# Adaptive-norm vectors of a streaming encoder step: weights moving, two condition columns stationary, four slices in four column groups of TensorE

## The chip, the cores and the metric

The kernel runs on one NeuronCore of a Trainium2 chip. The metric is the device time of one execution in microseconds; a run's time stands as the median of its executions. Line numbers are those of the kernel before (L797 is line 797), unless a sentence says that they are the changed kernel's.

## The reference

One inference step of a two-layer encoder over a prompt of 1024 tokens and a sample of 64 tokens, width 1024. What matters here is the first part of each layer:

```python
mod = jax.nn.silu(c) @ w_ada + b_ada
shift, scale, gate = jnp.split(mod, 3, axis=-1)
h = rms_norm(x, g_pre) * (1.0 + scale[:, None, :]) + shift[:, None, :]
q_a, k_a, v_a, gate_a, q_i, k_i, w_i, q_b, k_b, v_b, gate_b = split_cols(h @ w_in)
...
y = rms_norm(mixed @ w_out, g_post)
x = x + gate[:, None, :] * y
```

There are two condition vectors c of 1024 elements, one of the prompt and one of the sample. w_ada is 1024 x 3072 in f32 for each layer, 12.6 MB each. So `mod` is a product of a 2 x 1024 matrix with a 1024 x 3072 one. Between the two norms each layer has a sparse attention with a top-k search (the indexer), and a retention with four heads.

## The kernel before, in words

**Tiles and steps.** The tokens are nine tiles of 128: eight of the prompt and one (tile 8) of the sample. The columns of w_in and w_out are cut into ten chunks a layer: one for the indexer ("idx"), four for the retention heads ("ret"), one for the gate, two for attention, two for the output. A step is one chunk with one token tile: 180 steps in all, numbered by `step_of(l, c, t)`; steps 0 to 8 of layer 0 are idx, 9 to 44 ret, 45 to 53 gate. Each engine has its own program, written by hand, that loops `for i in range(-1, STEPS + 2)` and does in turn i the projection of step i + 1 (TensorE, `project`, in four quarters of 6 matmuls), the rotation of step i's rows (VectorE, `rope`, L1337 to L1358), the transposes of them (TensorE, L806, at the third quarter), and the later parts of steps i - 1 and i - 2 (L890, L894, L912, L921). "Step" below means such a turn of TensorE: turn i begins with the first projection matmul (L827) of step i + 1.

**Weights.** Each weight slice (128 rows of a chunk) is loaded by SP into the ring `w_raw`, split by ScalarE into a high part (L1018) and by GpSimd into the rest (L1224, semaphore `w_lo_ready`), and three matmuls take the two parts. The slices of the next chunk are loaded during this chunk's steps, one in each of the steps of tiles 0 to 7 and none in that of tile 8 (`weight_slice`). Turn i of ScalarE begins with the split of the slice that belongs to step i + 1.

**The adaptive-norm vectors.** w_ada of both layers is 96 slices of 128 rows x 512 columns. (l, grp, k) is layer, group of 512 columns and slice of the 1024 rows.

- `ADA_FIRST` (layer 0, groups 0 to 3: shift and scale) runs ahead of everything: 32 slices through nine buffers in `score`, each one matmul with the two condition columns (`silu_c`) stationary and the slice moving (L932), into four PSUM banks. ScalarE copies each bank's two rows (L1163), TensorE transposes them (L938), VectorE adds the bias and makes `pre_shift` and `pre_scale` (L1620, L1637).
- `ADA_LATER` (the other 64 slices) rides along with the retention steps of layer 0: `ADA_QUOTA` gives two to each step from 9 on, one behind the first and one behind the second quarter of the projection. Here each slice is four matmuls with 128 x 128 of the weights stationary and the two condition columns moving (L797), all accumulating in one bank, `spare`. They share the ring `w_raw` (`RAWS` = 3 places) with the weight slices; the order of the loads is `raw_items`, for each step its weight slice and then its ada slices. SP waits for a place to come free: for `ada_used` if it held an ada slice, for `w_lo_ready` if it held a weight slice (`load_raw`, L623 to L636). When all 64 are through, VectorE makes the rest of the vectors in seven operations.

An f32 matmul is two records in the trace, each with its own load of stationary columns.

**VectorE in the retention steps.** Beside the rotation and the retention's own work it carries the top-k search: passes that count scores over a threshold (L1418), 6.3 in each step of layer 0 and 5.9 in layer 1 (`QUOTAS`).

**What orders the work.** Each engine takes its instructions in program order and waits for semaphores; SP's queue of DMAs too. Transposes go through a ring of two banks (`turns`), taken in the order of the list `TURNS`.

Of the kernel before, what the change touches and what calls it, by code (L numbers as in the profile page):

```python
# [29 lines left out]
ALU = mybir.AluOpType  # L30
# [180 lines left out]
def att_slot(i, q):  # L211
# [7 lines left out]
    if kind(j - 1) == "att":  # L219
# [20 lines left out]
ADA_END = max(g for g in range(STEPS) if len(ada_slices(g)))  # L240
# [22 lines left out]
def plan_units():  # L263
# [4 lines left out]
    for i in range(-1, STEPS + 2):  # L268
        j = i - 1
        t = lct(j)[2]  # L270
        for q in range(QUARTERS):
# [30 lines left out]
RAWS = 3  # L302
# [70 lines left out]
def build(nc, x_prompt, x_sample, cache_k_a, cache_v_a, cache_kidx_a, state_s_b, c_prompt, c_sample,  # L373
# [4 lines left out]
    with ExitStack() as ctx:  # L378
# [26 lines left out]
        cols = sb("cols", [P, 4, NHB])  # L405
# [5 lines left out]
        vec_rows = sb("vec_rows", [P, P])  # L411
        vec = sb("vec", [P, P])
        silu_c = sb("silu_c", [P, 2 * KT])
# [49 lines left out]
        ada_rows = [U[0:2, 4096 + 512 * grp:4608 + 512 * grp] for grp in range(3)] + [turned[0:2, 0, 0:512]]  # L463
# [27 lines left out]
        ada_used = sem("ada_used")  # L491
        ada_rows_ready = sem("ada_rows_ready")
# [299 lines left out]
        def _(pe):  # L792
            def ada(bank_, l, grp, k, src, a, first, col0):

                for q in range(4):
                    j = grp * 4 + q - col0
                    ins = nc.tensor.matmul(bank_[:, 2 * j:2 * j + 2], src[:, q * P:(q + 1) * P],  # L797
                                           silu_c[:, k:2 * KT:KT], start=(first and q == 0), stop=False,
                                           skip_group_check=True)
                ins.then_inc(ada_used, 1)  # L800
# [129 lines left out]
            for a, (l, grp, k) in enumerate(ADA_FIRST):  # L930
                pe.wait_ge(ada_landed[a % ADAS], 16 * (a // ADAS + 1))
                nc.tensor.matmul(ada_banks[grp][0:2, :], silu_c[:, k:2 * KT:KT], ada_raw[:, a % ADAS, :],  # L932
                                 start=(k == 0), stop=(k == KT - 1)).then_inc(ada_used, 1)
            for grp in range(4):
                pe.wait_ge(ada_rows_ready, grp + 1)
                for q in range(4):
                    j = 4 * grp + q
                    ins = nc.tensor.transpose(out_bank[:, 2 * j:2 * j + 2], ada_rows[grp][:, q * P:(q + 1) * P],  # L938
                                              ident[0:2, 0:2])
# [10 lines left out]
            for i in range(-1, STEPS + 2):  # L950
                for q in range(QUARTERS):
                    if i + 1 < STEPS:
                        project(i + 1, q)
                    for a in ada_slices(i + 1)[q:q + 1]:
                        l, grp, k = ADA_LATER[a]
                        n = RAW_AT[("ada", a)]
                        if a == 0:
                            pe.wait_ge(x_squared, 2 * NT)
                        pe.wait_ge(raw_landed[n % RAWS], raw_value(n))
                        ada(spare, l, grp, k, w_raw[:, n % RAWS, :], a, a == 0, 16 if l == 0 else -8)  # L960
# [34 lines left out]
        def _(act):  # L995
            nv_rows = 2 * KT + DEPTH * 40
            turns.wait_full(act, "vec")
            nc.scalar.activation(silu_c[:], turns.bank("vec")[:, 0:2 * KT], ACT.Silu)
# [162 lines left out]
            for grp in range(4):  # L1161
                act.wait_ge(ada_used, len(ADA_FIRST) - 4 + grp + 1)
                nc.scalar.activation(ada_rows[grp], ada_banks[grp][0:2, :], ACT.Copy).then_inc(ada_rows_ready, 1)  # L1163
# [4 lines left out]
            for i in range(-1, STEPS + 2):  # L1168
# [5 lines left out]
                for q in range(QUARTERS):  # L1174
# [42 lines left out]
        def _(pool):  # L1217
# [34 lines left out]

            nc.gpsimd.memset(minus_half[:], -0.5).then_inc(consts_set, 1)
# [24 lines left out]
        def _(dve):  # L1278
# [342 lines left out]

            relu_count = [0]
# [20 lines left out]
            for i in range(-1, STEPS + 2):  # L1643
# [5 lines left out]
                if roots_input(i) is not None:  # L1649
                    unit = mean_squares(roots_input(i) + 1, 1, 2)  # L1650
                j = i - 1
# [51 lines left out]
                if i + 1 == ADA_END:  # L1703

                    dve.wait_ge(ada_used, len(ADA_FIRST) + 1 + len(ADA_LATER))
                    fence()
                    do(modulate(0, spare, 0, 2, post_gate))
                    do(modulate(1, spare, KT, 0, pre_shift))
                    do(modulate(1, spare, 2 * KT, 1, pre_scale))
                    do(modulate(1, spare, 3 * KT, 2, post_gate))  # L1710
                    fence()
                    do(nc.vector.scalar_tensor_tensor(pre_scale[:, 1], pre_scale[:, 1], 1.0, both(column(1, 1)),
                                                      ALU.add, ALU.mult))
                    do(nc.vector.tensor_tensor(post_gate[:, 0], post_gate[:, 0], both(column(0, 2)), ALU.mult))
                    signal(nc.vector.tensor_tensor(post_gate[:, 1], post_gate[:, 1], both(column(1, 2)), ALU.mult),
                           mods_ready, 2)
# [11 lines left out]
def decay_columns():  # L1728


    out = np.zeros((P, 4, NHB))
# [33 lines left out]
```

## Time and profile before

| | |
|---|---|
| median of 3 runs | 1709.49 us (1709.17 to 1709.5) |
| profiled execution | 1708.63 us |
| its span | 1706.9 us |
| TensorE, matmuls | 1539.2 us busy, 90% |
| TensorE, loads of stationary columns | 1317.7 us, 77% |
| VectorE | 1204.3 us, 71% |
| ScalarE | 647.3 us, 38% |
| GpSimd | 318.3 us, 19% |
| mean granted clock of TensorE | 0.965 |

The profile names engines PE (TensorE matmuls), PEld (its loads), DVE (VectorE), ACT (ScalarE), POOL (GpSimd) and SP. The busy share is a mean over stages that differ: the first 41 us with the 32 slices, the idx steps to 165 us, the retention steps of layer 0 to about 440 us, gate and attention, and layer 1 from about 900 us on, with its retention steps between 1020 and 1300 us.

### The profile page before, as it was taken

How to read it: one execution, taken by the hardware profiler on the slowest of the kernel's cores; microseconds unless marked ns; L12 is line 12 of the kernel's file. 1: busy time of each engine (PE TensorE's matmuls, PEld its weight loads, DVE VectorE, ACT ScalarE, POOL GpSimd, SP SyncE). 2: the span in 40 equal slices, each digit the busy share in tenths (PEclk: the TensorE clock that was granted, in tenths of full speed). 3: DMA queues.
4: the chain of work that ended last, by engine and by line, in shares of the span. 5: the costliest groups of instructions: out<-in, count | busy, mean ns of one | idle time of the engine just before them, and what ended most of it. 6: DMA issues, size and time to landing. Idle time of an engine off the chain costs nothing. (4 is left out here: it accounts for less than half of the span.)

```text
span 1706.9 us, 25816 instructions
## 1 busy us (share of the span) xinstructions
PE 1539.2 (90%) x8715; PEld 1317.7 (77%) x8715; DVE 1204.3 (71%) x3116; ACT 647.3 (38%) x1596; POOL 318.3 (19%) x277
## 2 busy tenths in 40 slices
PE   7769999999898999999975899998899799999997
PEld 1658888888678988888855777767678688988886
DVE  0687999999886655542366889999999765565224
ACT  2544222222215555554333442222321355555421
POOL 1541121222131001001134212212222100110100
PEclk9889999999999999999987999999999899999999
DMA  8202333332121112123233110111113111211224
GB/s 312 86 22 67 103 99 93 107 98 82 49 79 38 34 32 64 42 74 107 74 111 85 30 40 24 52 44 43 51 26 95 33 46 28 61 49 55 98 71 159
DMA packets 125193, 122.13 MB, mean 72 GB/s; under 512 B 33256, under 2 KB 94024, under 8 KB 125064
## 3 DMA queue, kind: packets, MB, share of 16 engines
q1 hardware_dynamic: 125064, 120.49, 23.7%
q8 instruction: 71, 1.16, 0.3%
q14 instruction: 58, 0.48, 0.1%
HBM read 93.54 MB, written 26.90 MB: 71 GB/s over the span
## 5 line engine op out<-in xcount | busy, mean ns | idle before, releaser
L827 PE MATMUL proj<-w_hi,h_hi 128*128 128x512 f32 (+2 forms) x1440 | 582.0, 404 | 1.1 <-POOL h_lo L1230 1.1
L829 PE MATMUL proj<-w_hi,h_lo 128*128 128x512 f32 (+2 forms) x1440 | 546.3, 379 | 0.0
L828 PE MATMUL proj<-w_lo,h_hi 128*128 128x512 f32 (+2 forms) x1440 | 544.4, 378 | 0.0
L1224 POOL TENSOR_TENSOR w_lo<-w_raw,w_hi 128x512 fp32r<-128x512 f32 (+2 forms) x160 | 205.1, 1282 | 929.2 <-ACT w_hi L1018 929.2
L1418 DVE TENSOR_SCALAR_CACHE_REDUCE U<-score,cand 128x384 bf16<-128x384 f32 x434 | 363.6, 883 | 2.2
L829 PEld LDWEIGHTS proj<-w_hi,h_lo 128*128 128x128 f32 x1440 | 277.8, 193 | 42.4
L827 PEld LDWEIGHTS proj<-w_hi,h_hi 128*128 128x128 f32 x1440 | 280.4, 195 | 32.6 <-POOL h_lo L1230 1.5
L828 PEld LDWEIGHTS proj<-w_lo,h_hi 128*128 128x128 f32 x1440 | 279.9, 194 | 31.9
L1123 ACT ACTIVATE U<-turn 128x512 f32<-128x512 f32 (+3 forms) x208 | 100.8, 487 | 156.8 <-PE turn L806 106.8
L870 PE MATMUL out_bank<-U 128*128 128x64 f32 x1248 | 156.5, 270 | 3.9 <-ACT U L1123 3.9
L806 PE MATMUL turn<-ident,U 128*128 128x128 f32 x768 | 130.7, 289 | 30.7 <-DVE U L1576 13.2
L1528 DVE CUSTOM_DVE_ANT_0 U<-logit,score 128x512 f32<-128x512 f32 (+3 forms) x144 | 84.6, 588 | 104.1 <-PE logit L843 93.6
L870 PEld LDWEIGHTS out_bank<-U 128*128 128x128 f32 x1248 | 151.5, 192 | 4.9 <-ACT U L1123 4.6
L806 PEld LDWEIGHTS turn<-ident,U 128*128 128x128 f32 x768 | 98.5, 148 | 60.8 <-issue 41.9
L1142 ACT ACTIVATE U<-U,neg_max 128x128 f32<-128x128 f32 (+7 forms) x144 | 108.8, 756 | 54.6 <-DVE neg_max L1532 52.7
L1087 ACT ACTIVATE U<-turn 128x256 f32<-128x256 f32 x72 | 27.7, 385 | 268.5 <-PE turn L806 268.5
L842 PE MATMUL logit<-keys_hi,q_hl 128*128 128x512 f32 (+4 forms) x296 | 112.5, 380 | 18.0 <-ACT U L1134 12.7
L806 PE MATMUL turn<-ident,turned 128*128 128x128 f32 x414 | 73.7, 293 | 52.9 <-DVE turned L1356 34.4
L806 PEld LDWEIGHTS turn<-ident,turned 128*128 128x128 f32 x414 | 51.4, 151 | 77.6 <-DVE turned L1356 37.6
L1241 POOL TENSOR_TENSOR rstd<-means,minus_half 128x3 f32<-128x3 f32 (+2 forms) x52 | 40.6, 780 | 369.5 <-DVE means L1503 202.2
L1018 ACT ACTIVATE w_hi<-w_raw 128x512 fp32r<-128x512 f32 (+2 forms) x160 | 95.1, 594 | 33.0 <-DMA w_raw<-in_w_in_dram 18.7
L843 PE MATMUL logit<-keys_lo,q_hl 128*128 128x512 f32 (+4 forms) x296 | 105.7, 361 | 0.0
(124 smaller groups left out, 1894.4 us busy)
## 6 DMA issues: line engine op xcount, KB each, us to landing
w_raw<-in_w_in_dram SPq DMA_DIRECT2D x80, 256.0 KB, 3.0
w_raw<-in_w_ada_dram SPq DMA_DIRECT2D x64, 256.0 KB, 3.0
score<-mixed_dram SPq DMA_DIRECT2D x36, 256.0 KB, 2.9
U<-in_x_prompt_dram SPq DMA_DIRECT2D x16, 512.0 KB, 4.1
score<-in_w_ada_dram SPq DMA_DIRECT2D x32, 256.0 KB, 4.5
w_raw<-in_w_out_dram SPq DMA_DIRECT2D x32, 256.0 KB, 3.5
mixed_dram<-U SPq DMA_DIRECT2D x24, 192.0 KB, 2.1
gates_dram<-U SPq DMA_DIRECT2D x18, 256.0 KB, 2.0
```

Source lines behind the costliest of these rows:

```text
L806: ins = nc.tensor.transpose(turns.bank(key)[:, n * P:(n + 1) * P], piece, ident[:])
L827: nc.tensor.matmul(out, h_hi[:, k, tile], hi, start=(k == 0), stop=False)
L828: nc.tensor.matmul(out, h_hi[:, k, tile], lo, start=False, stop=False)
L829: ins = nc.tensor.matmul(out, h_lo[:, k, tile], hi, start=False, stop=(k == KT - 1))
L842: nc.tensor.matmul(dst, q_hl[:, s, h, :], keys_hi[:, k0 + a:k0 + a + m], start=True, stop=False)
L843: logits.filled(nc.tensor.matmul(dst, q_hl[:, s, h, :], keys_lo[:, k0 + a:k0 + a + m], start=False, stop=True), key)
L870: ins = nc.tensor.matmul(out_bank[:, h * HD:(h + 1) * HD], probsT[:, slot, b * P:(b + 1) * P], v, start=(kb == 0), stop=(kb == nblk - 1))
L1018: nc.scalar.activation(w_hi[:, s % WS, 0:w], w_raw[:, n % RAWS, 0:w], ACT.Copy).then_inc(w_hi_ready, 1)
L1123: turns.take(nc.scalar.activation(probsT[:, u % PTS, 0:m], turns.bank(key)[:, 0:m], ACT.Copy), key)
L1142: nc.scalar.activation(probs[n % 3][:, 0:w], probs[n % 3][:, 0:w], ACT.Exp, bias=neg_max[:, n % 4:n % 4 + 1], scale=ATT_SCALE, accum_out=r ...
L1224: nc.gpsimd.tensor_tensor(w_lo[:, s % WS, 0:w], w_raw[:, n % RAWS, 0:w], w_hi[:, s % WS, 0:w].bitcast(F32), ALU.subtract).then_inc(w_lo_re ...
L1418: ins = nc.vector.tensor_scalar(found[:, n % 2, 0:valid_keys(t)], s, cand[:, j:j + 1].bitcast(F32) if b else 0.0, extra(j), ALU.is_ge, ALU ...
```

## The change

- A slice, in both places, is one f32 matmul with 32 stationary columns (the two of `silu_c`, and 30 of zeros) and 512 moving. Slice (grp, k) writes the 32 partitions at `32 * ((grp + k) % 4)` of its bank, so that slices one behind another go to different column groups of TensorE.
- `ADA_LATER` is ordered by group. `ADA_QUOTA` gives four slices to every second step from step 10 on (the last is step 40), all behind the second quarter of the projection, after a wait for all four. One group is two such quads.
- When a group is through, ScalarE copies the whole bank `spare` (128 partitions) to `ada_row`; TensorE adds the four column groups and turns the row in four f32 matmuls with 128 x 128 of the row stationary and a selector of two columns moving (`ada_columns`), into a bank of `turns`; VectorE adds the bias (`modulate_group`). `ADA_FIRST` is landed by the same `ada_columns`.
- `RAWS` is 4. `vec_rows`, `vec` and `silu_c` move into the free end of `U`.

```diff
-ADA_LATER = [(0, grp, k) for k in range(KT) for grp in (4, 5)] + \
-            [(l, grp, k) for l in range(1, DEPTH) for k in range(KT) for grp in range(6)]
-ADA_QUOTA = {step_of(0, RET0, 0) + n: 2 for n in range(NHB * NT)}
+ADA_GROUPS = [(0, 4), (0, 5)] + [(l, grp) for l in range(1, DEPTH) for grp in range(6)]
+ADA_LATER = [(l, grp, k) for l, grp in ADA_GROUPS for k in range(KT)]
+ADA_QUOTA = {step_of(0, RET0, 1) + 2 * n: 4 for n in range(NHB * NT // 2 - 1)}
...
+def ada_group(i):
+
+    ends = [a for a in ada_slices(i) if a % KT == KT - 1]
+    return ends[0] // KT if ends else None
...
-RAWS = 3
+RAWS = 4
...
+            def ada(bank_, grp, k, src):
+
+                at = 32 * ((grp + k) % 4)
+                nc.tensor.matmul(bank_[at:at + 32, :], silu_c[:, k, :], src, start=(k < 4), stop=(k >= 4),
+                                 skip_group_check=True).then_inc(ada_used, 1)
+
+            def ada_columns(out, row):
 
                 for q in range(4):
+                    ins = nc.tensor.matmul(out[:, 2 * q:2 * q + 2], row[:, q * P:(q + 1) * P], cols[:, 4, 0:2],
+                                           start=True, stop=True, skip_group_check=True)
+                return ins
...
                 for q in range(QUARTERS):
                     if i + 1 < STEPS:
                         project(i + 1, q)
...
+                    if q == 1:
+                        for a in ada_slices(i + 1):
+                            n = RAW_AT[("ada", a)]
+                            pe.wait_ge(raw_landed[n % RAWS], raw_value(n))
+                        for a in ada_slices(i + 1):
+                            l, grp, k = ADA_LATER[a]
+                            if a == 0:
+                                pe.wait_ge(x_squared, 2 * NT)
+                            if k == 0 and a:
+                                pe.wait_ge(ada_copied, a // KT)
+                            ada(spare, grp, k, w_raw[:, RAW_AT[("ada", a)] % RAWS, :])
+                    if q == 0 and 0 <= i < STEPS and ada_group(i) is not None:
+                        n = ada_group(i)
+                        turns.wait_free(pe, ("ada", n))
+                        pe.wait_ge(ada_copied, n + 1)
+                        turns.filled(ada_columns(turns.bank(("ada", n))[:, 0:8], ada_row), ("ada", n))
...
+                if i + 1 < STEPS and ada_group(i + 1) is not None:
+                    n = ada_group(i + 1)
+                    act.wait_ge(ada_used, len(ADA_FIRST) + 1 + (n + 1) * KT)
+                    if n:
+                        turns.wait_full(act, ("ada", n - 1))
+                    nc.scalar.activation(ada_row, spare[:], ACT.Copy).then_inc(ada_copied, 1)
                 if i + 1 < STEPS:
                     take_projection(i + 1)
...
+                if 0 <= i < STEPS and ada_group(i) is not None:
+                    modulate_group(ada_group(i))
```

TensorE, turn 11 of its loop, from the projection's last matmul of the first quarter to behind its second quarter; proj is the projection's bank, L912 the retention's output of two steps back, L890 and L894 its scores. Before:

```order
L829 MATMUL proj<-w_hi,h_lo 128x512
L797 MATMUL spare<-silu_c,w_raw 128x2 [waits raw_landed2]
L797 MATMUL spare<-silu_c,w_raw 128x2 x3
L912 MATMUL out_bank<-rows,U 128x128 [waits logit_taken0,out_taken]
L827 MATMUL proj<-w_hi,h_hi 128x512 [waits w_lo_ready]
L828 MATMUL proj<-w_lo,h_hi 128x512
L829 MATMUL proj<-w_hi,h_lo 128x512
L827 MATMUL proj<-w_hi,h_hi 128x512 [waits w_lo_ready]
L828 MATMUL proj<-w_lo,h_hi 128x512
L829 MATMUL proj<-w_hi,h_lo 128x512
L797 MATMUL spare<-silu_c,w_raw 128x2 [waits raw_landed0]
L797 MATMUL spare<-silu_c,w_raw 128x2 x3
```

The same place in the changed kernel (lines are its own; L840 to L842 is the projection, L925 was L912, L903 was L890):

```order
L842 MATMUL proj<-w_hi,h_lo 128x512
L925 MATMUL out_bank<-rows,U 128x128 [waits logit_taken0,out_taken]
L840 MATMUL proj<-w_hi,h_hi 128x512 [waits w_lo_ready]
L841 MATMUL proj<-w_lo,h_hi 128x512
L842 MATMUL proj<-w_hi,h_lo 128x512
L840 MATMUL proj<-w_hi,h_hi 128x512 [waits w_lo_ready]
L841 MATMUL proj<-w_lo,h_hi 128x512
L842 MATMUL proj<-w_hi,h_lo 128x512
L805 MATMUL spare<-w_raw,U 32x512 [waits raw_landed2,raw_landed3,raw_landed1,raw_landed0]
L805 MATMUL spare<-w_raw,U 32x512 x3
L903 MATMUL logit<-U 128x128 [waits logit_taken0,turn_taken1]
```

The two slices of four small matmuls are gone; four slices of one matmul each stand behind the second quarter, behind one wait for all four places of the ring, and every second step has none.

SP, the loads into w_raw for the first retention steps (L631 a weight slice, L623 ada slices, L690 a store of a rotated key). Before:

```order
L631 DMA w_raw<-in_w_in_dram 128x4x128 [waits w_lo_ready]
L623 DMA w_raw<-in_w_ada_dram 128x512 [waits ada_used] x2
L690 DMA out_dram<-turned 64x64 [waits rope_done]
L631 DMA w_raw<-in_w_in_dram 128x4x128 [waits w_lo_ready]
L623 DMA w_raw<-in_w_ada_dram 128x512 [waits ada_used] x2
```

In the changed kernel (L640 a weight slice, L632 ada slices, L699 the store):

```order
L640 DMA w_raw<-in_w_in_dram 128x4x128 [waits w_lo_ready]
L632 DMA w_raw<-in_w_ada_dram 128x512 [waits w_lo_ready] x4
L699 DMA out_dram<-turned 64x64 [waits rope_done]
L640 DMA w_raw<-in_w_in_dram 128x4x128 [waits ada_used] x2
L632 DMA w_raw<-in_w_ada_dram 128x512 [waits ada_used] x2
L632 DMA w_raw<-in_w_ada_dram 128x512 [waits w_lo_ready] x2
```

The last two ada slices of a quad now wait for `w_lo_ready`: the third takes the place of the weight slice of the step before, the fourth that of the weight slice loaded just ahead of its own quad.

## Rows read from the trace of the kernel before

**Rows 1.** The page, busy time, share of the span and instructions
```profile
PE 1539.2 (90%) x8715; PEld 1317.7 (77%) x8715; DVE 1204.3 (71%) x3116; ACT 647.3 (38%) x1596; POOL 318.3 (19%) x277
```

**Rows 2.** Stretches: length, busy time of each engine, granted clock, DMA share, GB/s
```profile
220.00:260.00 40.00, 40.00 (x235) 34.79 (x234) 38.67 (x109) 11.12 (x30) 10.05 (x9) 1.00 0.34 100
...
1060.00:1100.00 40.00, 36.53 (x180) 28.40 (x178) 38.71 (x111) 11.47 (x31) 11.01 (x10) 1.00 0.21 55
...
80.00:100.00 20.00, 14.44 (x82) 12.69 (x80) 18.63 (x37) 10.30 (x25) 11.27 (x9) 0.91 0.17 43
...
20.00:36.00 16.00, 16.00 (x39) 3.19 (x38) 0.00 (x0) 2.36 (x5) 5.01 (x6) 1.00 1.06 385
```

**Rows 3.** Waits of VectorE from 166 to 412 us: total, times, longest
```profile
DVE by_cos L1337 <- ACT rows L1050: 0.4, 2, 0.3
```

**Rows 4.** Groups of TensorE by form: busy us, mean ns, idle before
```profile
L797 PE MATMUL spare<-silu_c,w_raw 128*128 128x2 f32 x512 | 60.6, 240 | 0.0
```

**Rows 5.** Timeline of TensorE, turns 39 and 40: start us, us
```profile
407.10 0.40 PE L827 MATMUL proj<-w_hi,h_hi 128*128 128x512 f32 x1
...
408.48 0.95 PE L797 MATMUL spare<-silu_c,w_raw 128*128 128x2 f32 x8
409.29 0.47 PE L912 MATMUL out_bank<-rows,U 128*128 128x128 f32 x2
...
411.20 0.95 PE L797 MATMUL spare<-silu_c,w_raw 128*128 128x2 f32 x8
...
415.52 0.40 PE L827 MATMUL proj<-w_hi,h_hi 128*128 128x512 f32 x1
...
416.90 0.38 PE L912 MATMUL out_bank<-rows,U 128*128 128x128 f32 x2
...
422.34 0.40 PE L827 MATMUL proj<-w_hi,h_hi 128*128 128x512 f32 x1
```

**Rows 6.** Timelines of turn 38: its first matmul, split, lowering, next load
```profile
398.88 0.40 PE L827 MATMUL proj<-w_hi,h_hi 128*128 128x512 f32 x1
...
399.63 0.64 ACT L1018 ACTIVATE w_hi<-w_raw 128x512 fp32r<-128x512 f32 x1
...
400.34 1.27 POOL L1224 TENSOR_TENSOR w_lo<-w_raw,w_hi 128x512 fp32r<-128x512 f32 x1 [1.17 <-ACT w_hi L1018]
...
401.63 0.33 SPq L633 DMA_DIRECT2D w_raw<-in_w_in_dram  x1
```

**Rows 7.** Line 623, all 64 loads of ada slices, from issue to landing
```profile
DMA to landing us min/median/max: 2.5/3.0/4.9
```

**Rows 8.** Timeline of VectorE: the rotations of steps 11 and 41 begin
```profile
173.03 0.43 DVE L1337 TENSOR_TENSOR by_cos<-rows,cos_b 128x256 f32<-128x256 f32 x1
...
426.94 0.42 DVE L1337 TENSOR_TENSOR by_cos<-rows,cos_b 128x256 f32<-128x256 f32 x1
```

**Rows 9.** Timelines of turn 9: place free after lowering; slice behind the second quarter
```profile
158.93 0.39 SPq L631 DMA_DIRECT2D w_raw<-in_w_in_dram  x1
...
159.38 0.95 PE L797 MATMUL spare<-silu_c,w_raw 128*128 128x2 f32 x8
```

**Rows 10.** Timelines of the start, and two kinds of DMA issues
```profile
11.46 3.51 PE L932 MATMUL proj<-score,silu_c 128*2 128x512 f32 x4 [4.00 <-DMA score<-in_w_ada_dram]
14.81 1.88 PE L932 MATMUL logit<-score,silu_c 128*2 128x512 f32 x4
16.53 1.88 PE L932 MATMUL proj<-score,silu_c 128*2 128x512 f32 x4
...
40.76 0.59 ACT L1163 ACTIVATE turned<-logit 2x512 f32<-2x512 f32 x1 [0.27 <-PE logit L932]
...
41.91 0.18 DVE L1620 TENSOR_TENSOR pre_shift<-out_bank,vec 128x16 f32<-128x16 f32 x1 [27.76 <-PE out_bank L938]
...
score<-in_w_ada_dram SPq DMA_DIRECT2D x32, 256.0 KB, 4.5
...
w_raw<-in_w_in_dram SPq DMA_DIRECT2D x8, 162.0 KB, 4.0
```

More of the change, by code:

```diff
@@ L239 @@
 assert sum(ADA_QUOTA.values()) >= len(ADA_LATER)
-ADA_END = max(g for g in range(STEPS) if len(ada_slices(g)))
+def ada_group(i):
+    ends = [a for a in ada_slices(i) if a % KT == KT - 1]
+    return ends[0] // KT if ends else None
 def weight_slice(g):
@@ L270, in plan_units @@
         t = lct(j)[2]
+        if 0 <= i < STEPS and ada_group(i) is not None:
+            turns.append(("ada", ada_group(i)))
         for q in range(QUARTERS):
@@ L462, in build @@
         y0 = score[:, 0:SCORE_COLS].rearrange("p (t n) -> p t n", t=NT)
-        ada_rows = [U[0:2, 4096 + 512 * grp:4608 + 512 * grp] for grp in range(3)] + [turned[0:2, 0, 0:512]]
+        ada_rows = [U[:, 4096 + 512 * grp:4608 + 512 * grp] for grp in range(3)] + [turned[:, 0, 0:512]]
+        ada_row = U[:, 5120:5632]
+        vec_rows = vec = U[:, 5632:5760]
+        silu_c = U[:, 5760:6016].rearrange("p (k n) -> p k n", n=32)
         ada_raw = score[:, 0:SCORE_COLS].rearrange("p (t n) -> p t n", t=ADAS)
@@ L491, in build @@
         ada_used = sem("ada_used")
+        ada_zeroed = sem("ada_zeroed")
+        ada_copied = sem("ada_copied")
         ada_rows_ready = sem("ada_rows_ready")
@@ L931, in _ @@
                 pe.wait_ge(ada_landed[a % ADAS], 16 * (a // ADAS + 1))
-                nc.tensor.matmul(ada_banks[grp][0:2, :], silu_c[:, k:2 * KT:KT], ada_raw[:, a % ADAS, :],
-                                 start=(k == 0), stop=(k == KT - 1)).then_inc(ada_used, 1)
+                ada(ada_banks[grp], grp, k, ada_raw[:, a % ADAS, :])
             for grp in range(4):
                 pe.wait_ge(ada_rows_ready, grp + 1)
[L936 to L939, printed above, removed]
+                ins = ada_columns(out_bank[:, 8 * grp:8 * grp + 8], ada_rows[grp])
             ins.then_inc(ada_used, 1)
@@ L953, in _ @@
                         project(i + 1, q)
[L954 to L960, printed above, removed]
+                    if q == 1:
[14 more added lines that the diff above has]
+                        turns.filled(ada_columns(turns.bank(("ada", n))[:, 0:8], ada_row), ("ada", n))
                     if q == 0:
@@ L1620, in modulate, with modulate_group @@
                 return nc.vector.tensor_tensor(dst[:, l], sums, both(column(l, 0)[:, what * KT:(what + 1) * KT, :]), ALU.add)
+            def modulate_group(n):
+                l, grp = ADA_GROUPS[n]
+                what, k = grp // 2, grp % 2 * 4
+                key = ("ada", n)
+                dst = (pre_shift, pre_scale, post_gate)[what][:, l, k:k + 4, :]
+                bias = column(l, 0)[:, what * KT + k:what * KT + k + 4, :].to_broadcast([P, 4, 2])
+                turns.wait_full(dve, key)
+                take(turns, nc.vector.tensor_tensor(dst, turns.bank(key)[:, 0:8].rearrange("p (k s) -> p k s", s=2),
+                                                    bias, ALU.add), key)
             relu_count = [0]
@@ L1728, in decay_columns @@
 def decay_columns():
-    out = np.zeros((P, 4, NHB))
+    out = np.zeros((P, 5, NHB))
+    out[0::32, 4, 0] = 1.0
+    out[1::32, 4, 1] = 1.0
     i = np.arange(P)
```

41 lines of the change are left out of this document (15 added, 26 removed).

## The prediction

> **What bounds the kernel now.** I read the page first: TensorE is busy for 90% of the span [rows 1], so it looks like the only bound. The table of stretches corrects that. In layer 0's retention steps, where all 64 later slices of the adaptive-norm weights are multiplied, TensorE is busy for 40.00 of 40 us and VectorE for 38.67. In layer 1's retention steps, with the same work but no slices, VectorE has the same 38.71 while TensorE has 36.53 [rows 2]. The waits say the rest: from 166 to 412 us VectorE waits 0.4 us in all [rows 3]; what is missing to 40 us are the gaps between its own instructions. So in layer 0 two engines run at their limit side by side. VectorE began the rotation of step 11 at 173.03 us and that of step 41 at 426.94: 253.9 us for 30 steps, 8.46 each, **16.9 us a pair**, without waiting [rows 8]. Taking work off TensorE there gives nothing by itself; only what precedes 173 us, and any new wait, can show in the time.
>
> A step's work on TensorE: from 407.10 to 415.52 it took 8.42 us with two slices [rows 5]. A slice is eight records (512 records for 64 slices, [rows 4]), 0.81 us from 408.48 to 409.29, and the matmul behind it is recorded with 0.47 us, against 0.38 at 416.90 where none is ahead: 0.08 more. Two slices are 1.8 us and a step without them 6.64 (the next one took 6.82, with a short wait in it). To the end of its second quarter such a step takes 411.20 - 407.10 - 0.89 = 3.2 us, and from behind the second slice to the next step 415.52 - 412.01 = 3.5.
>
> **The change part by part.** Times below are against the profiled execution (1708.63 us, span 1706.9); the median of the runs is 0.9 us above it.
>
> 1. *What four slices cost now.* One f32 matmul with two columns stationary and 512 moving is two records, and two slices (four records) take 16.53 - 14.81 = 1.72 us: 0.43 a record, 0.86 a slice [rows 10]. That is the new form's length too, no shorter than the old 0.81. All gain rests on different column groups running side by side, which no row of this trace shows. Bounds for a quad: nothing side by side, 8 x 0.43 + 0.15 for entering and leaving = 3.6 us; everything side by side, 2 x 0.43 + 0.15 = 1.0, since the two records of one matmul use the same columns. If matmuls start in program order, and the second record of a group must follow its first by 0.43, then the next group's first can start only with it: 5 x 0.43 + 0.15 = **2.3 us**, which I take. On paper the quads save 64 x 0.89 - 16 x 2.3 = 20 us of TensorE.
>
> 2. *The start.* The DMA moves 385 GB/s from 20 to 36 us [rows 2], and TensorE works its 32 slices off without idle. At 0.43 to 0.53 us each they no longer hold it up; the DMA does. Behind the first slice (11.46 us) come 31 slices of 256 KB and 8 weight slices of 162 KB, 9.4 MB or 24.6 us: the last lands at 36.0. Add 0.9 for its matmul, 0.8 for the copy by ScalarE (0.59 [rows 10], the three before it paced by the landings), and four f32 matmuls of the old slice's form, 0.8 + 0.1: 38.6, where the copy of now starts at 40.76 and VectorE goes on at 41.91, 0.2 behind the last transpose. **-3.0 us**; between 0 (DMA slower) and -3.5.
>
> 3. *Steps 8 to 10.* Six slices leave TensorE's path: -5.3 us. The first quad comes in step 9, behind its second quarter, at 159.38 - 0.81 = 158.6 us of the old clock. It waits for all four slices, and here the buffers matter. The ring w_raw has four places and the order of loads is weight slice, four ada slices, weight slice: the fourth ada slice takes the place of the weight slice just ahead, which GpSimd must have lowered. That slice is split only at the head of the very step in which the quad stands. In step 9 the place came free at 158.93 [rows 9]; 2.9 us of landing [rows 7] gives 161.9: a stall of 3.3 us. -5.3 + 2.3 + 3.3 = **+0.3 us**.
>
> 4. *The fifteen pairs from step 11 to 40.* In each pair the quad's step repeats this chain. Counted from its first projection matmul at 398.88: ScalarE splits at 399.63, GpSimd starts at 400.34 and the place is free at 401.63, 2.75 us in [rows 6]. It starts from the end of the projection before, which TensorE itself makes, so a TensorE that is faster elsewhere doesn't shorten it. Landing 2.8 and 0.1 to start: the quad begins at 5.65 where the work ahead ends at 3.2, a **stall of 2.4 us**. The step is 5.65 + 2.3 + 3.5 = 11.45. The other step is 6.64, and in every second pair four matmuls of 0.2 turn the landed row: +0.45 on average. The pair: **18.5 us**, against VectorE's 16.9. Fourteen pairs are so; in one (token tile 8, no weight slice) the place is free early and TensorE needs 16.1. Sum 14 x 18.5 + 16.1 = 275.5 for what took 253.9: **+21.7 us**. Bounds by the landing (2.5 to 3.0 us): -4 and +3; by the quad: below.
>
> 5. *Edits at nothing.* ScalarE's eight copies (0.6 us) stand behind the quad and ahead of the projection's end, on an engine busy for 11 of 40 us; without that cover 5 us. VectorE's eight additions replace four; each waits for the landed row 2.4 us into a step and holds that step's rotation back 1.5 us, 1.4 us before TensorE asks for it. If VectorE were the bound, they would cost 1 us in all. SP's queue waits longer in the fourth slice's place; behind it stand a rotated key's or a state's store, which nobody needs. GpSimd's clearing at the start is hidden by the first DMAs.
>
> Sum: -3.0 + 0.3 + 21.7 = +19.0; from the median 1709.5, **1728 us**.
>
> **The rivals.**
>
> - *Everything side by side* (the quad 1.0 us). For it: the groups write different partitions. Against: two records of one matmul share columns. Pair 17.2, just over VectorE's 16.9: 14 x 17.2 + 14.8 = 255.6, +1.7; start -3.0; steps 8 to 10: -1.0. Sum -2, with 1 us for VectorE's additions: **1708 us**, no change.
> - *More side by side than I take* (1.45 us). The rows show only the 0.43 us of one record after another; from 2.3 to 1.45 in 16 quads are 14 us less: **1715 us**. The Trainium skill (TensorE: Matmul & The Clock Gate, Part 3) has three column groups 2.38 times as fast as one after the other; the estimate for eight records by it is this 1.45. No run here shows it yet.
> - *Nothing side by side* (3.6 us). The start stays TensorE's, +0.5 for the longer turning; steps 8 to 10 +1.6; pairs of 19.8, 14 x 19.8 + 17.4 = 294.6, +40.7. Sum +43: **1752 us**. For it: the two loads of stationary columns lie between the matmuls in program order, and no row shows matmuls overlapping.
> - *The fourth slice is there in time, faster.* Place: its landing in a quad's step. Stall and quad together may take 16.9 - 13.3 - 0.45 = 3.1 us until TensorE's pair passes VectorE's, so with a quad of 2.3 it decides at a stall of 0.8, a landing 4.0 us into the step. Then VectorE sets the pairs as before, and -3.0 - 5.3 + 2.3 + 1 = -5: **1704 us**. Against it: the chain of rows 6 and the landing, 5.6 us.
> - *The clock falls.* In the index steps, busy for 14.44 of 20 us with waits in between, TensorE was granted 0.91 of its full 2.4 GHz, that is 18% of the time at 1.2 GHz; in layer 1, busy at 36.53 of 40, the clock stayed at 1.00 [rows 2]. The new pairs are busy for 16.1 of 18.5, between the two. At 0.91, 3.3 us of a pair run at half speed, 1.7 us more, of which a third falls ahead of the stall: 15 x 1.1 = 17, **1745 us**. The Trainium skill (TensorE: Matmul & The Clock Gate, HAM oscillation) warns of this very pattern, a wait for a DMA between every group of matmuls.
>
> **How the numbers follow.** My forecast 0.42, the clock 0.07, nothing side by side 0.15, the quad of 1.45 us 0.08, everything side by side 0.10, the fourth slice in time 0.18. About 0.2% (3.4 us) is what a measurement can tell. Faster 0.18; same 0.10; slower 0.72. The forecast's own range is 1722 to 1734. The range reaches from the faster rival to the clock's with its bound, 1703 to 1748, and leaves out only the serial case.
>
> **What would show it.** Right: quads of about 2.3 us with starts 0.43 apart; ahead of the quads waits for w_raw's DMA of 2 to 3 us, some 15 of them, none in the step of tile 8; VectorE idle by 1 to 2 us a pair where it now has none; VectorE's first step of norm vectors near 38.9. Wrong: no such waits (then I misread the ring); quads of 1 or of 3.6 us; a granted clock under 1.00 between 170 and 430 us.

## The result, and the profile after

The changed kernel takes 1724.65 us (median of four runs, 1717.26 to 1726.59), the kernel before 1709.33 beside it: a ratio of 1.0089, 95% interval 1.0070 to 1.0108. It is slower by about 15 us. The forecast was 1728, with 1703 to 1748 as range and slower as the likeliest sign. The profiled execution is the quickest of the four: 1717.26 us, span 1715.5.

The page, busy time of each engine:

```profile
PE 1514.1 (88%) x8411; PEld 1274.1 (74%) x8411; DVE 1203.9 (70%) x3120; ACT 652.3 (38%) x1604; POOL 318.0 (19%) x278
```

The stretches that answer to [rows 2], with the same columns:

```profile
220.00:260.00 40.00, 35.24 (x173) 27.10 (x173) 36.44 (x100) 9.76 (x26) 7.89 (x7) 0.91 0.31 88
1060.00:1100.00 40.00, 36.28 (x178) 28.28 (x177) 38.65 (x114) 11.46 (x32) 9.74 (x9) 1.00 0.14 35
...
20.00:36.00 16.00, 15.59 (x42) 2.74 (x40) 0.00 (x0) 3.17 (x7) 4.63 (x6) 1.00 1.06 387
```

TensorE lost 25 us of busy time over the span, and the kernel is slower all the same. In layer 0's retention steps neither engine is full now: TensorE is busy for 35.24 of 40 us, VectorE for 36.44 where it was 38.67, and the granted clock is 0.91 where it was 1.00. Layer 1, without slices, is as it was. So look for a new wait and for the clock.

Waits of TensorE from 150 to 430 us (total, times, longest):

```profile
PE spare L805 <- DMA w_raw<-in_w_ada_dram: 37.2, 15, 3.3
```

Waits of VectorE from 166 to 430 us; before there was 0.4 us [rows 3]:

```profile
DVE U L1496 <- PE logit L903: 6.6, 7, 2.2
DVE post_gate L1657 <- PE turn L811: 5.7, 3, 2.5
DVE by_cos L1364 <- ACT rows L1070: 3.0, 3, 1.2
DVE pre_scale L1657 <- PE turn L811: 2.9, 2, 1.5
DVE pre_shift L1657 <- PE turn L811: 0.7, 1, 0.7
```

The timeline of TensorE: two of the quads (four slices, eight records), and what follows the second:

```profile
174.78 1.06 PE L805 MATMUL spare<-w_raw,U 128*32 128x512 f32 x8 [2.39 <-DMA w_raw<-in_w_ada_dram]
175.78 0.49 PE L903 MATMUL logit<-U 128*128 128x128 f32 x2
...
192.61 1.06 PE L805 MATMUL spare<-w_raw,U 128*32 128x512 f32 x8 [2.41 <-DMA w_raw<-in_w_ada_dram]
...
194.12 0.77 PE L840 MATMUL proj<-w_hi,h_hi 128*128 128x512 f32 x1
194.69 0.63 PE L841 MATMUL proj<-w_lo,h_hi 128*128 128x512 f32 x1
...
198.03 0.39 PE L840 MATMUL proj<-w_hi,h_hi 128*128 128x512 f32 x1
```

Three things are to be seen. The wait ahead of a quad is 2.4 us, as worked out. The quad itself is 1.0 us (175.78 - 174.78), not 2.3. And within two us of the second wait the projection's matmuls take 0.63 us instead of 0.39 for some 3.4 us: TensorE was granted 1.2 GHz there instead of 2.4. Before, the granted clock is 1.00 in all stretches of 20 us from 150 to 450.

VectorE begins the rotations of steps 11 and 41, the answer to [rows 8]:

```profile
171.81 0.47 DVE L1364 TENSOR_TENSOR by_cos<-rows,cos_b 128x256 f32<-128x256 f32 x1
...
443.00 0.42 DVE L1364 TENSOR_TENSOR by_cos<-rows,cos_b 128x256 f32<-128x256 f32 x1
```

271.2 us for what took 253.9: +17.3, where +21.7 was forecast. Step 11 begins 1.2 us earlier than before (171.81 against 173.03), so step 41 begins 16.1 us later. At the end of the span only 8.6 remain in this execution. Behind step 41 no slice is left and of the change only the ring's fourth place still acts. By the mean granted clock (0.961 of 1715.5 us, of which 28 us at half speed belong to the steps above, against 0.965 of 1706.9) TensorE stood at 1.2 GHz, twice the missing share of the span, for some 106 us elsewhere, before for some 119; by this estimate the difference is worth up to 6.5 of the 7.5 us.

The start, the answer to [rows 10], timelines of TensorE and then of VectorE:

```profile
35.39 1.71 PE L805 MATMUL logit<-score,U 128*32 128x512 f32 x4
37.03 2.84 PE L811 MATMUL out_bank<-cols,U 128*128 128x2 f32 x24
39.74 1.22 PE L811 MATMUL out_bank<-cols,turned 128*128 128x2 f32 x8
...
41.07 0.17 DVE L1647 TENSOR_TENSOR pre_shift<-out_bank,U 128x16 f32<-128x16 f32 x1 [27.24 <-PE out_bank L811]
```

The last slices are multiplied at 35.4 to 36.5, as forecast, but sixteen column matmuls (32 records) stand between them and VectorE, 3.9 us of TensorE. VectorE goes on 0.84 us earlier than before, not 3.0.

### The profile page after: what moved, and what is told of

Same layout as the page of the kernel before. It is cut to its first block and busy times, and to the rows that moved or that the text cites. A ratio compares the mean times of both kernels' runs of the same rounds, so it can differ in the third digit from the quotient of the medians.

```text
span 1715.5 us, 25267 instructions
## 1 busy us (share of the span) xinstructions
PE 1514.1 (88%) x8411; PEld 1274.1 (74%) x8411; DVE 1203.9 (70%) x3120; ACT 652.3 (38%) x1604; POOL 318.0 (19%) x278
## 5 line engine op out<-in xcount | busy, mean ns | idle before, releaser
L840 PE MATMUL proj<-w_hi,h_hi 128*128 128x512 f32 (+2 forms) x1440 | 585.1, 406 | 1.0 <-POOL h_lo L1256 1.0
L842 PE MATMUL proj<-w_hi,h_lo 128*128 128x512 f32 (+2 forms) x1440 | 546.1, 379 | 0.0
L842 PEld LDWEIGHTS proj<-w_hi,h_lo 128*128 128x128 f32 x1440 | 278.5, 193 | 43.1
L840 PEld LDWEIGHTS proj<-w_hi,h_hi 128*128 128x128 f32 x1440 | 281.9, 196 | 33.0 <-POOL h_lo L1256 1.6
L855 PE MATMUL logit<-keys_hi,q_hl 128*128 128x512 f32 (+4 forms) x296 | 110.7, 374 | 16.3 <-ACT U L1154 12.2
L1038 ACT ACTIVATE w_hi<-w_raw 128x512 fp32r<-128x512 f32 (+2 forms) x160 | 95.2, 595 | 30.5 <-DMA w_raw<-in_w_in_dram 17.6
```

The source lines that it names most:

```text
L840: nc.tensor.matmul(out, h_hi[:, k, tile], hi, start=(k == 0), stop=False)
L842: ins = nc.tensor.matmul(out, h_lo[:, k, tile], hi, start=False, stop=(k == KT - 1))
L855: nc.tensor.matmul(dst, q_hl[:, s, h, :], keys_hi[:, k0 + a:k0 + a + m], start=True, stop=False)
L1038: nc.scalar.activation(w_hi[:, s % WS, 0:w], w_raw[:, n % RAWS, 0:w], ACT.Copy).then_inc(w_hi_ready, 1)
```

## The experiments

The theory after the result: the wait for the fourth slice (its place in the ring comes free only by the split at the head of the same step) costs TensorE 2.4 us in each pair of steps, and such waits make the granted clock fall, which costs more time behind them. The rivals: the column-group matmuls themselves lower the clock; the quads are quick for a reason other than their groups; the start's gain is elsewhere.

**The changed kernel again**, no edit.

> The changed kernel once more, as a partner for the three beside it and for a second profile. Both theories expect about 1724 us (1717 to 1727), the wait of TensorE for the fourth slice 15 times at 2.4 us and once at 3.3, and four slices in 1.0 us. The theory that the stalls make the granted clock fall expects falls between 150 and 430 us again, not of the same number and not at the same places, each right behind a stall; the theory that the falls of the first profile were chance expects the clock near 1.00 there.

Measured: 1722.57 us (1717.5 to 1726.1), ratio 1.0091 [1.0055, 1.0126]. 15 waits for slices between 150 and 450 us, 35.9 us in all. The clock fell at other places (0.98, 0.92 and 0.91 in the stretches 150:240, 240:330 and 330:430 us, against 0.94, 0.94 and 0.97 in the first profile), and the thirty steps took 274.9 us instead of 271.2. The falls are no chance of one profile; their places and number are.

**The quad behind the fourth quarter.**

```diff
-                    if q == 1:
+                    if q == 3:
                         for a in ada_slices(i + 1):
```

> The four slices stand behind the step's fourth quarter instead of its second, nothing else. Stall theory: TensorE comes to them 6.6 us into the step, the fourth slice has landed at 5.65, so the 15 waits of 2.4 us go; a pair of steps is VectorE's 16.9 us or less (with 1.0 us of slices for four times 0.9 it may be a little less), the granted clock stays at 1.00 between 170 and 430 us, and step 41 is again some 254 us behind step 11: 1703 to 1709 us. Rival (the matmuls in column groups themselves make the clock fall, or cost elsewhere): the waits go, but falls stay behind the slices, and the time comes down by 3 us or less, 1720 to 1724 us.

Measured: 1696.63 us, ratio 0.9945 [0.9925, 0.9964], about 26 us under the changed kernel beside it and 8 under the kernel before. Waits of TensorE from 150 to 430 us:

```profile
PE turn L819 <- DVE turned L1385: 15.4, 21, 1.3
PE out_bank L925 <- DVE U L1496: 4.1, 6, 1.8
```

No wait for a slice is left; TensorE waits for VectorE instead. The clock is 1.00 in every stretch of 20 us from 150 to 450, with the same quads of 1.0 us in it. So the column groups don't lower the clock. The thirty steps took 251.6 us. The time is 6 us under the low end of what the stall theory expected. Some 5 us of that are the level of these runs (the kernel before beside them has 1704.4, where the expectation was made from 1709.3), but the thirty steps are 2 us shorter than its 254 too, so it lacked something.

**The quad behind the third quarter.**

```diff
-                    if q == 1:
+                    if q == 2:
                         for a in ada_slices(i + 1):
```

> The four slices stand behind the third quarter. Stall theory: TensorE comes to them about 5.0 us into the step, so each wait is about 0.6 us instead of 2.4; the pair of steps is then VectorE's, 16.9 us: 1704 to 1711 us, within 3 us of the kernel with them behind the fourth quarter. Rival (any wait for a slice makes the clock fall, however short): falls stay, 1712 to 1720 us.

Measured: 1689.57 us, ratio 0.9906 [0.9882, 0.9930], better than the kernel before by 15 us and than the changed one by 33. Waits of TensorE from 150 to 430 us:

```profile
PE spare L805 <- DMA w_raw<-in_w_ada_dram: 11.3, 12, 1.9
PE turn L819 <- DVE turned L1385: 4.6, 9, 1.0
PE out_bank L925 <- DVE U L1496: 3.8, 5, 1.8
```

And its stretches (length, TensorE busy, granted clock, DMA share, GB/s):

```profile
150.00:240.00 90.00, 83.51 (x445) 1.00 0.36 105
240.00:330.00 90.00, 84.28 (x442) 1.00 0.35 103
330.00:430.00 100.00, 92.47 (x482) 1.00 0.28 85
```

Waits of 0.9 us on average (the longest 1.9) don't lower the clock where 2.4 us did, and the thirty steps took 244.25 us (167.00 to 411.25), 16.3 a pair. That is less than the 16.9 which I had taken for VectorE's bound: the surprise that a later experiment explains.

**One column group for all.**

```diff
-                at = 32 * ((grp + k) % 4)
+                at = 32 * (grp % 4) if bank_ is spare else 32 * ((grp + k) % 4)
```

> All eight slices of a later group of 512 go through one and the same group of 32 columns, so that no two of them can stand side by side (the sums of the eight overwrite one another by halves, so the later norm vectors are wrong). Side-by-side theory: four slices take 8 records of 0.43 us, 3.5 us instead of 1.0, and with the wait unchanged a pair of steps goes from 16.8 to about 19.3: 14 times 2.5 is 35 us more than the changed kernel, some 1757 us. Rival (the four slices are quick for another reason, and the column groups are not needed): 1.0 us again, and no change from 1724.

Measured: 1757.0 us (two runs), ratio 1.0292 [1.0219, 1.0364]. A quad at full clock, from TensorE's timeline:

```profile
202.00 3.59 PE L805 MATMUL spare<-w_raw,U 128*32 128x512 f32 x8 [2.29 <-DMA w_raw<-in_w_ada_dram]
```

Eight records one behind the other are 8 x 0.43 = 3.4 us, recorded to the end 3.6; over four groups they are 1.0. The expected 35 us came to 34 (1757.0 against 1722.6), the serial bound of the prediction's step 1 is measured, and the groups are what makes the quad quick.

**The wait kept, the matmuls made small.** This leaves out all but 32 of the 512 columns of each later slice's product.

```diff
-                            ada(spare, grp, k, w_raw[:, RAW_AT[("ada", a)] % RAWS, :])
+                            at = 32 * ((grp + k) % 4)
+                            nc.tensor.matmul(spare[at:at + 32, 0:32], silu_c[:, k, :],
+                                             w_raw[:, RAW_AT[("ada", a)] % RAWS, 0:32], start=(k < 4), stop=(k >= 4),
+                                             skip_group_check=True).then_inc(ada_used, 1)
```

> The waits for the slices stay, but each of the later matmuls moves only 32 columns instead of 512 (most of the product is left out, the later norm vectors are wrong). Stall theory: the 15 waits of 2.4 us stay, the slices take 0.1 to 0.3 us instead of 1.0, and the granted clock still falls behind some of the stalls between 150 and 430 us: about 12 us under the changed kernel, 1710 to 1717. Rival (the matmuls in column groups make the clock fall): the clock stays at 1.00 there, with the waits as before, and the time is lower by the falls too, 1700 to 1706.

Measured: 1711.03 us (eight runs, 1699.2 to 1713.7), ratio 1.0016 [0.9998, 1.0033]. A quad, and the stretches:

```profile
173.00 0.34 PE L974 MATMUL spare<-w_raw,U 128*32 128x32 f32 x8 [2.36 <-DMA w_raw<-in_w_ada_dram]
```

```profile
150.00:240.00 90.00, 75.81 (x411) 0.98 0.32 95
240.00:330.00 90.00, 80.00 (x437) 0.96 0.36 107
330.00:430.00 100.00, 87.82 (x474) 0.97 0.29 88
```

The 15 waits are there (35.5 us) and the clock still falls (some 17 us at half speed by these rows), with next to nothing in the column groups. Together with the two moved quads this settles that the waits make the clock fall and the groups don't. The profiled execution (span 1697.4) is the quickest of eight and doesn't stand for the median.

What these edits don't separate is the length of a single wait from the sum of TensorE's idle time: moving the quad lessens both. A stretch of the kernel before, in the attention steps, speaks against the sum alone. TensorE is busy for 97% of it, more than in the kernel with the quad behind the fourth quarter (its row from 290 to 310 us stands last), and yet its clock falls (0.69 from 600 to 605 us), just behind its longest wait:

```profile
600.00:650.00 50.00, 48.55 (x348) 46.35 (x349) 26.68 (x76) 25.85 (x62) 4.41 (x3) 0.97 0.14 40
PE turn L806 <- DVE q_hl L1374: 2.6, 3, 2.0
...
290.00:310.00 20.00, 17.35 (x90) 12.12 (x90) 19.39 (x57) 5.40 (x15) 4.45 (x4) 1.00 0.32 92
```

That wait of 2.0 us is hardly longer than the 1.9 us which passed without a fall behind the third quarter, so no limit can be read from these runs.

**The kernel before, with the split later.** In the kernel with the quad behind the third quarter VectorE's rotations were shorter. The rows of groups, first of the kernel before (173.03 to 426.94 us), then of that kernel (167 to 411.25):

```profile
L1337 DVE TENSOR_TENSOR by_cos<-rows,cos_b 128x256 f32<-128x256 f32 x31 | 21.3, 688 | 0.5 <-ACT rows L1050 0.4
```

```profile
L1364 DVE TENSOR_TENSOR by_cos<-rows,cos_b 128x256 f32<-128x256 f32 x30 | 13.5, 451 | 0.0
```

In the kernel before, twelve operations of the rotation (L1337 and L1358) between 160 and 430 us take 1.0 to 1.5 us instead of 0.42, and each of the twelve lies over GpSimd's lowering of a weight slice (1.3 us, also with two inputs from SBUF) by 0.7 to 1.2 us. One of them:

```profile
199.03 1.17 DVE L1337 TENSOR_TENSOR by_cos<-rows,cos_b 128x256 f32<-128x256 f32 x1
...
198.66 1.26 POOL L1224 TENSOR_TENSOR w_lo<-w_raw,w_hi 128x512 fp32r<-128x512 f32 x1 [1.66 <-ACT w_hi L1018]
```

That could have been the bound of the kernel before, and a gain without any column group:

```diff
-                if i + 1 < STEPS:
-                    if weight_slice(i + 1) is not None:
-                        split_weights(weight_slice(i + 1))
                 for q in range(QUARTERS):
                     if q == 0:
                         late(i - 2)
+                        if i + 1 < STEPS and weight_slice(i + 1) is not None:
+                            split_weights(weight_slice(i + 1))
```

> The kernel before, with one edit: ScalarE splits the step's weight slice behind the step's late part instead of ahead of it, some 2 us later, so that GpSimd's 1.3 us of splitting no longer lies over VectorE's rotation (14 of some 70 of those operations take 1.3 us instead of 0.43 between 170 and 430 us). If VectorE with that lengthening bounds the pair of steps, the time between its rotations of steps 11 and 41 falls from 253.9 us towards 245 and the total to 1695 to 1702 us, and column groups are not needed for that part of the gain. Rival (TensorE bounds the pair of the kernel before, and only the change's shorter ada work lets VectorE run free): the long operations go, VectorE waits for TensorE instead, and the time stays within 2 us of the kernel before.

Measured: 1710.5 us, ratio 1.0018 [1.0001, 1.0035]. Its group of rotations:

```profile
L1336 DVE TENSOR_TENSOR by_cos<-rows,cos_b 128x256 f32<-128x256 f32 x31 | 13.1, 423 | 1.4 <-ACT rows L1050 0.9
```

VectorE's busy time in the thirty steps fell from 245.1 to 238.7 us, and the steps took 254.3 us against 253.9. The rival holds: relieving VectorE alone gives nothing, because TensorE sets the pair. VectorE's 38.67 of 40 us [rows 2] was partly time spent lying over GpSimd. Freed, it waits for TensorE (5.7 us for the matmuls of L890).

Relieving TensorE alone gives little too. In the kernel with the quad behind the fourth quarter some rotations still lie over GpSimd, and VectorE, which waits for only 0.6 us there, takes 251.6 us for the thirty steps. Its stretch and its group of rotations:

```profile
169.90:421.52 251.62, 233.38 (x1214) 174.53 (x1213) 242.89 (x691) 69.28 (x186) 53.66 (x47) 1.00 0.33 99
L1364 DVE TENSOR_TENSOR by_cos<-rows,cos_b 128x256 f32<-128x256 f32 x30 | 15.7, 523 | 0.0
```

Behind the third quarter nearly all of these overlaps are gone as well, and the steps take 244.25. That explains the surprise of that kernel: the gain takes both, TensorE relieved and the rotations clear of GpSimd.

**The start, three ways.** First the old start in the changed kernel, then in the one with the quad behind the third quarter (which was run twice more as partner, 1692.21 us and 0.9924 [0.9897, 0.9950], then 1692.68 and 0.9933 [0.9914, 0.9952]). The core of both edits:

```diff
-                ada(ada_banks[grp], grp, k, ada_raw[:, a % ADAS, :])
+                nc.tensor.matmul(ada_banks[grp][0:2, :], silu_c[:, k, 0:2], ada_raw[:, a % ADAS, :],
+                                 start=(k == 0), stop=(k == KT - 1)).then_inc(ada_used, 1)
...
-                ins = ada_columns(out_bank[:, 8 * grp:8 * grp + 8], ada_rows[grp])
+                for q in range(4):
+                    j = 4 * grp + q
+                    ins = nc.tensor.transpose(out_bank[:, 2 * j:2 * j + 2], ada_rows[grp][0:2, q * P:(q + 1) * P],
+                                              ident[0:2, 0:2])
```

> The start is that of the kernel before (two stationary columns in each of the first 32 matmuls, copies of two rows, sixteen transposes), the rest is the changed kernel. If the new start's matmuls that add the column groups eat most of what it saves, as the profile says (VectorE goes on at 41.07 us against 41.91), the time is 0.8 us above the changed kernel (0 to 2). Rival, the term as predicted: the start saves 3.0 us, and the time is 3 us above the changed kernel.

> As its partner, with the start of the kernel before (two stationary columns, two copied rows, sixteen transposes). Reading so far: the new start is worth 0.8 us, so the first modulation comes about 0.8 us later behind the last slice and the total is 0 to 2 us above its partner's. Rival, the term as predicted (3.0 us): 3 us above.

Measured: in the changed kernel 1727.62 us, ratio 1.0142 [1.0103, 1.0181], 5 above its partner; in the other 1699.96, ratio 0.9963 [0.9947, 0.9980], 7 above its partner. From the first slice's matmul to VectorE's first modulation the four profiles with the old start took 30.4 to 31.3 us, the eight with the new one and in the same load order 29.2 to 30.5: **1.1 us** on average. The rest of the 5 and 7 us isn't at the start: at step 41's rotation the second kernel is 2.6 us ahead of its partner (414.21 against 416.81), at its end 8.9 behind. It loses nothing in layer 1's retention steps, where both have the clock at 1.00, and most where the clock falls in both, for longer in this kernel (0.94 against 0.96 from 1200 to 1340 us, 0.98 against 0.99 from there to 1680). Whether the old start makes the clock stay low for longer or chance does is open. So neither side of these expectations held in the total.

Then the loads group by group, so that the first three groups could be copied and turned under the loads:

```diff
-ADA_FIRST = [(0, grp, k) for k in range(KT) for grp in range(4)]
+ADA_FIRST = [(0, grp, k) for grp in range(4) for k in range(KT)]
...
-            for grp in range(4):
-                pe.wait_ge(ada_rows_ready, grp + 1)
-                ins = ada_columns(out_bank[:, 8 * grp:8 * grp + 8], ada_rows[grp])
+                if k == 2 and grp or a == len(ADA_FIRST) - 1:
+                    g = grp - 1 if k == 2 else grp
+                    pe.wait_ge(ada_rows_ready, g + 1)
+                    ins = ada_columns(out_bank[:, 8 * g:8 * g + 8], ada_rows[g])
...
-                act.wait_ge(ada_used, len(ADA_FIRST) - 4 + grp + 1)
+                act.wait_ge(ada_used, KT * (grp + 1))
```

> The slices behind the third quarter once more, as the partner of the next kernel on the same chip. Both theories expect 0.990 to 0.994 of the kernel before, and a clock of 1.00 between 170 and 430 us.

> As the kernel beside it, and the first 32 slices are loaded group by group, so that the copies and the twelve column matmuls of the first three groups stand under the loads and only the last group's four come behind the last slice. If twelve times 0.24 us is what the start's term missed, VectorE's first modulation comes 2.9 us earlier than beside it (38.0 to 39.5 instead of 40.8 to 42.8), and the time is 2 to 3 us lower. Rival (something else ends the wait there, the last slice's landing or the copy in front of it, or the hidden turns behind it): VectorE goes on less than 1 us earlier, and the time is the same within 1 us.

Measured: 1700.06 us, ratio 0.9955 [0.9940, 0.9970], 8 above its partner. ScalarE's timeline and TensorE's show why:

```profile
28.80 0.47 ACT L1039 ACTIVATE w_hi<-w_raw 128x324 fp32r<-128x324 f32 x1 [1.25 <-DMA w_raw<-in_w_in_dram]
29.18 0.58 ACT L1184 ACTIVATE U<-proj 128x512 f32<-128x512 f32 x1
```

```profile
29.81 1.87 PE L811 MATMUL out_bank<-cols,U 128*128 128x2 f32 x8 [8.22 <-ACT U L1184]
```

The copy stands behind eight splits in ScalarE's order, TensorE waited 8.2 us for it, and the ring of nine loads stood behind TensorE. I had read neither queue. The next edit put the three turnings behind slices 26, 28 and 30:

```diff
-                if k == 2 and grp or a == len(ADA_FIRST) - 1:
-                    g = grp - 1 if k == 2 else grp
+                if a in (26, 28, 30, 31):
+                    g = (26, 28, 30, 31).index(a)
```

> The slices behind the third quarter, as the partner of the two kernels beside it on this chip: 0.990 to 0.995 of the kernel before.

> As its partner, with the first 32 slices loaded group by group, and the first three groups' column matmuls behind the slices 26, 28 and 30, when ScalarE has split all eight weight slices and can copy (28.8 us in the traces so far), so that nothing holds the ring of nine loads. If twelve times 0.24 us is what the start's term missed and the attempt before failed by the copy's place in ScalarE's order alone, no wait of 8 us stands in the start, the column matmuls behind the last slice are four, VectorE's first modulation comes at 38 to 40 us instead of 40.8 to 42.8, and the total is 2 to 3 us under its partner's. Rival (the later steps absorb it, or the loads in this order are slower): the total is within 1 us of its partner's.

Measured: 1692.42 us, ratio 0.9936 [0.9912, 0.9960]; its partner has 0.9933 [0.9914, 0.9952]. No wait of 8 us, and no gain. TensorE's timeline:

```profile
34.52 1.05 PE L811 MATMUL out_bank<-cols,U 128*128 128x2 f32 x8
35.51 1.05 PE L805 MATMUL logit<-score,U 128*32 128x512 f32 x4
36.49 1.05 PE L811 MATMUL out_bank<-cols,U 128*128 128x2 f32 x8
37.47 1.05 PE L805 MATMUL logit<-score,U 128*32 128x512 f32 x4
38.46 1.05 PE L811 MATMUL out_bank<-cols,U 128*128 128x2 f32 x8
39.44 1.05 PE L805 MATMUL logit<-score,U 128*32 128x512 f32 x2
41.17 1.05 PE L811 MATMUL out_bank<-cols,turned 128*128 128x2 f32 x8 [0.69 <-ACT turned L1184]
```

The columns of a group take 0.98 us wherever they stand, two slices take 0.98 here, and loads of two slices 1.35: each pair of slices gives room for 0.4 us, and three turnings so near the end need 2.9. The slices are pushed behind their landings. The first modulation comes 29.85 us behind the first slice, beside it 29.86. The twelve matmuls are what the term missed; that they can be hidden isn't shown. An earlier place (behind slice 22, say) wasn't tried.

## Why the prediction was right or wrong, by its steps

**What bounds the kernel** was half wrong. I took both engines to be at their limit, so that taking work off TensorE gave nothing. The kernel with the later split shows that TensorE set the 16.9 us: VectorE lost 6.4 us of busy time and the steps stayed at 254. VectorE stood close behind, with 16.8 us a pair where its rotations went on lying over GpSimd, but 16.3 where they hardly did; so the 16.9 was no fixed bound of it. Nearly full isn't full when part of the busy time is an operation drawn out by another engine. The Trainium skill (GPSIMD Engine Reference, Specifications) says that GpSimd shares its SBUF interfaces with VectorE and contends with VectorE instructions that have two SBUF inputs; the trace agrees, with 688 ns on average instead of 423 for the two-input rotation.

**Step 1, the quad**: forecast 2.3 us, measured 1.0, the lower bound that I had given. The inference that the next group's first record must wait for a group's second one was wrong: eight matmuls over four groups take two records' time. The serial bound, 3.6, is what one group alone gave. The Trainium skill (TensorE: Matmul & The Clock Gate, Part 3, Measured speedup vs the span model) takes the span of packed tiles as one matmul's length and some 4 ns for each further tile; two rounds of 0.43 and the edges are 1.0, and the trace agrees. The rival of 1.45 us, from that part's three-group speed-up, was too dear.

**Step 2, the start**: forecast -3.0, measured -0.84 in the profile and -1.1 over twelve profiles. The landing was right. I had counted the column matmuls of the last group and not the twelve of the three others, which stand behind all 32 slices in program order: 12 x 0.24 = 2.9 us. The instruction count was in the diff.

**Step 3** was right in its wait (3.3 us, measured 3.32). Its term was +0.3; step 11's rotation began 1.2 us earlier than before, of which 0.84 are the start, so it came to -0.4, the quad of 1.0 us again.

**Step 4**, the stall, was right to the tenth: 2.4 us, in every quad's step except the one of token tile 8, by the chain of split, lowering, free place and landing. Moving the quad behind the third quarter (0.9 us of waiting on average) or the fourth (none) gave 33 and 26 us back. But the sum of the fifteen pairs, 275.5 us against 271.2 measured, is near by luck: two errors nearly cancel. With the quad of 1.0 us it would have been 255.6, the value of the first rival. The rest is the clock: it stood at half speed for 12%, 12% and 6% of three stretches of 90, 90 and 100 us, 28 us in all, which costs up to 14; in the second profile 4%, 16% and 18%, 36 us, up to 18. 255.6 + 14 = 269.6 and 255.6 + 18 = 273.6 stand against 271.2 and 274.9. So the total of 1728 against 1724.65 is luck in the same measure. The stall was foreseen; the sixteen quads were some 20 us too dear in sum, the start 2 us too hopeful, and the clock, which made up for the quads, stood at nothing in the forecast.

**The clock rival** had 0.07 and its mechanism is real: granted clock 0.91 in the stretch shown, falls behind the waits. I had weighed the busy share (16.1 of 18.5 us lay between a stage that kept its clock and one that didn't) and not the wait itself. The Trainium skill (TensorE: Matmul & The Clock Gate, HAM oscillation) describes a wait for a DMA between groups of matmuls that lowers the clock; the trace agrees for waits of 2.4 us, and shows none of it for waits of 0.9.

**The rival in which the fourth slice is there in time** named the place that decides, and the two moved quads made it true: 1697 and 1690 us, below the 1704 that it gave. Some 5 us of that are the level of those runs (the kernel before beside them has 1704.4, not 1709.5), the rest is the pair, then 16.3 to 16.8 us and not 16.9.

## What to carry to other kernels

Work that is made shorter must also be made startable: before four transfers are gathered into one burst, follow each one's buffer back to the instruction that frees it. Here the burst belonged one quarter of a step later, which turned +0.9% into -0.7 to -0.9%. When an engine looks nearly full beside the one that is full, look whether its long instructions lie over another engine's before taking it for a second bound. And where a matmul's result is handed on, count the small matmuls of all groups that stand behind the last one, not only those of the last group.

## What the runs showed that I had not expected

- Eight f32 records with 32 stationary and 512 moving columns take 1.0 us over four column groups and 3.4 to 3.6 in one; both records of all four slices fit two rounds of 0.43.
- A wait of 2.4 us for a DMA once in a pair of 18 us, in an engine otherwise busy, was enough to bring falls of the granted clock to 1.2 GHz; waits of 0.9 us on average were not. Not every such wait brought a fall.
- The places of the falls differ between executions and between kernels that agree in a stage, and the total differs by 5 to 9 us with them (1717 to 1727 us for the changed kernel). A difference of a few us far behind the edited stage can't be put down to the edit.
- VectorE's rotation of 0.42 us takes 1.0 to 1.5 us when it lies over GpSimd's two-input subtraction of 1.3 us by 0.7 to 1.2 us. In the kernel before, whose steps TensorE sets, that costs no time.
